# Summing the modulation vectors over the partitions: float32 turns by a column of ones, or two fp32r parts against a matrix of ones

## The edit

`turn` goes. For each of the 12 sums ScalarE rounds `acc` to an fp32r part `hi`, VectorE subtracts for the rest `lo`, and TensorE multiplies a 128 x 128 matrix of ones with `hi` and with `lo` (512 columns each) into the whole of bank 7, so that every partition holds all 512 sums. VectorE multiplies the bank with the identity, four times side by side, and reduces along the row, which keeps the number that belongs to each partition. The steps follow the last multiply of a sum by 2, 3, 5 and 7 pieces (merge) or 1, 2, 3 and 4 tiles (MLP). In the merge stage every eighth piece now has two multiplies, and a load is issued two pieces after its buffer's last use.

```diff
-    def turn(self, pe):
-        k, c = self.kernel, self.turns
-        pe.wait_ge(*k.ada_used.at(2 * c + 2))
-        for j in range(4):
-            ins = pe.matmul(k.bank[7][:, 4 * c + j:4 * c + j + 1], self.acc[:, c % 2, j * P:(j + 1) * P], k.ones[:, 0:1],
-                            start=True, stop=True)
-        ins.then_inc(*k.mod_turned.one())
-        self.turns += 1
+    def scalar(self, act, n):
...
+        while 2 <= self.loads < self.HALVES and self.half_done(self.loads - 2) <= n - 2:
+            self.load(act)
+        c = self.due(n, 0)
+        if c is not None:
+            act.wait_ge(*k.ada_used.at(2 * c + 2))
+            if c:
+                act.wait_ge(*k.mod_summed.at(c))
+            act.activation(self.hi, self.acc[:, c % 2, :], ACT.Copy).then_inc(*k.mod_first.one())
+    def tensor(self, pe, n):
...
+        c = self.due(n, 2)
+        if c is not None:
+            pe.wait_ge(*k.mod_second.at(c + 1))
+            if c:
+                pe.wait_ge(*k.mod_kept.at(c))
+            else:
+                pe.wait_ge(*k.mod_ones.at(1))
+            pe.matmul(k.bank[7], self.ones, self.hi, start=True, stop=False)
+            pe.matmul(k.bank[7], self.ones, self.lo[c % 2], start=False, stop=True)\
+              .then_inc(*k.mod_summed.one())
+    def vector(self, dve, n):
+        k = self.kernel
+        for _ in range(self.steps(n)):
+            if self.ops < self.HALVES * self.OPS:
+                self.multiply(dve)
+        c = self.due(n, 1)
+        if c is not None:
+            dve.wait_ge(*k.mod_first.at(c + 1))
+            acc = self.acc[:, c % 2, :]
+            dve.tensor_tensor(self.lo[c % 2], acc, self.hi.bitcast(F32), ALU.subtract).then_inc(*k.mod_second.one())
+        c = self.due(n, 3)
+        if c is not None:
+            dve.wait_ge(*k.mod_summed.at(c + 1))
+            own = self.acc[:, c % 2, :].rearrange("p (j q) -> p j q", j=4)
+            dve.tensor_tensor(own, k.bank[7].rearrange("p (j q) -> p j q", j=4),
+                              k.ident[:].unsqueeze(1).broadcast_to([P, 4, P]), ALU.mult).then_inc(*k.mod_row.one())
+            dve.wait_ge(*k.mod_row.all())
+            dve.tensor_reduce(k.mods[:, self.l, 4 * c:4 * c + 4], own, AX_X, ALU.add).then_inc(*k.mod_kept.one())
...
-        guest = Modulation(self, 0)
+        guest = Modulation(self, 0, lambda n: 2 if n % 8 == 7 else 1, (2, 3, 5, 7))
...
-        guest = Modulation(self, 1) if l == 0 else None
+        guest = Modulation(self, 1, lambda t: 2, (1, 2, 3, 4)) if l == 0 else None
```

More of the change, by code:

```diff
@@ L361, with __init__, due @@
     OPS = 4
-    def __init__(self, kernel, l):
+    def __init__(self, kernel, l, steps, lags):
         self.kernel, self.l = kernel, l
-        self.w, self.acc = kernel.take(2, 4, 512), kernel.take(2, 512)
-        self.source = kernel.a["ada_w_2"][l]
-        self.loads = self.ops = self.turns = 0
+        kernel.take(-kernel.top % 8)
+        self.w = kernel.take(2, 4, 512)
+        rounded = kernel.nc.alloc_sbuf_tensor_at(f"modulation_parts_{l}", [P, 1536 + P], F32R,
+                                                 offset=kernel.arena_at + 4 * kernel.top)
+        self.acc = kernel.take(2, 512)
+        self.lo = [rounded[:, 512 * b:512 * b + 512] for b in range(2)]
+        self.hi, self.ones = rounded[:, 1024:1536], rounded[:, 1536:1536 + P]
+        kernel.take(512 + P)
+        self.source = kernel.a["ada_w_2"][l]
+        self.loads = self.ops = 0
+        self.steps, self.lags = steps, lags
+        ops, self.last = 0, []
+        for n in itertools.count():
+            ops += steps(n)
+            while len(self.last) < self.HALVES // 2 and ops >= 8 * len(self.last) + 8:
+                self.last.append(n)
+            if len(self.last) == self.HALVES // 2:
+                break
+        self.end = self.last[-1] + max(lags) + 1
+    def due(self, n, what):
+        n -= self.lags[what]
+        return self.last.index(n) if n in self.last else None
     def load(self, eng):
@@ L386, in multiply @@
             if c >= 2:
-                dve.wait_ge(*k.mod_turned.at(c - 1))
+                dve.wait_ge(*k.mod_kept.at(c - 1))
             ins = dve.tensor_scalar(acc, self.w[:, half, j, :], by, None, ALU.mult)
@@ L396, in multiply @@
         self.ops += 1
-    def turn(self, pe):
-        k, c = self.kernel, self.turns
-        pe.wait_ge(*k.ada_used.at(2 * c + 2))
-        for j in range(4):
-            ins = pe.matmul(k.bank[7][:, 4 * c + j:4 * c + j + 1], self.acc[:, c % 2, j * P:(j + 1) * P], k.ones[:, 0:1],
-                            start=True, stop=True)
-        ins.then_inc(*k.mod_turned.one())
-        self.turns += 1
+    def scalar(self, act, n):
+        k = self.kernel
+        if n == 0:
+            act.activation(self.ones, k.ones[:], ACT.Copy).then_inc(*k.mod_ones.one())
+        while 2 <= self.loads < self.HALVES and self.half_done(self.loads - 2) <= n - 2:
[6 more added lines that the diff above has]
+            act.activation(self.hi, self.acc[:, c % 2, :], ACT.Copy).then_inc(*k.mod_first.one())
@@ new lines, in half_done @@
+    def half_done(self, q):
+        ops = 0
+        for n in itertools.count():
+            ops += self.steps(n)
+            if ops >= 4 * q + 4:
+                return n
+    def tensor(self, pe, n):
+        k = self.kernel
+        c = self.due(n, 2)
[8 more added lines that the diff above has]
+              .then_inc(*k.mod_summed.one())
@@ L409, in finish @@
         assert self.ops == 4 * self.HALVES
-        dve.wait_ge(*k.mod_turned.at(self.HALVES // 2))
+        dve.wait_ge(*k.mod_kept.at(self.HALVES // 2))
         b = PAR["ada_b_2"] + 48 * l
         mod = k.mods[:, l, :]
-        dve.tensor_tensor(mod, k.bank[7][:, 0:48], k.par[:, b:b + 48], ALU.add).then_inc(*k.mod_row.one())
+        dve.tensor_tensor(mod, mod, k.par[:, b:b + 48], ALU.add).then_inc(*k.mod_row.one())
         dve.wait_ge(*k.mod_row.all())
@@ L436, in __init__ @@
         self.arena = sb("arena", [P, ARENA])
+        self.arena_at = at
         def part(name, shape, offset):
@@ L479, in __init__ @@
         self.mod_row = Signal(nc, "mod_row_ready")
-        self.mod_turned = Signal(nc, "mod_turned")
+        self.mod_ones, self.mod_first = Signal(nc, "mod_ones_ready"), Signal(nc, "mod_first_part")
+        self.mod_second, self.mod_summed = Signal(nc, "mod_second_part"), Signal(nc, "mod_summed")
+        self.mod_kept = Signal(nc, "mod_kept")
         self.nc_pos = sb("positions", [P, NT], I32)
@@ L2075, in _ @@
                 for n in range(len(pieces) + PIECES):
-                    if guest and n >= 6 and (n - 6) % 4 == 0 and guest.loads < guest.HALVES:
-                        guest.load(act)
+                    if guest:
+                        guest.scalar(act, n)
                     if n < len(pieces):
@@ L2102, in _ @@
                             dve.wait_ge(*pe_done.at(n - PIECES + 1))
-                        if guest and guest.ops < guest.HALVES * guest.OPS:
-                            guest.multiply(dve)
+                        if guest:
+                            guest.vector(dve, n)
                         for j, (src, hi, lo) in enumerate(splits(n)):
@@ L2110, in _ @@
                 if guest:
+                    for n in range(len(pieces), guest.end):
+                        guest.vector(dve, n)
                     guest.finish(dve)
@@ L2116, in _ @@
                     tile = tiles[t]
-                    if guest and n >= 10 and (n - 10) % 8 == 0:
-                        guest.turn(pe)
+                    if guest:
+                        guest.tensor(pe, n)
                     if k0 == 0 and t >= NB:
@@ L2139, in _ @@
                         self.w.release(pe_done)
-                while guest and guest.turns < guest.HALVES // 2:
-                    guest.turn(pe)
+                for n in range(len(pieces), guest.end if guest else 0):
+                    guest.tensor(pe, n)
             @block.sync
@@ L2866, in _ @@
                         split(t + 1)
-                    if guest and t >= 3 and t % 2 and guest.loads < guest.HALVES:
-                        guest.load(act)
+                    if guest:
+                        guest.scalar(act, t)
                     if way == "up":
@@ L2899, in _ @@
                         split(t + 1)
-                    for _ in range(2 if guest and guest.ops < guest.HALVES * guest.OPS else 0):
-                        guest.multiply(dve)
+                    if guest:
+                        guest.vector(dve, t)
                     if way == "up":
@@ L2923, in _ @@
                     x = hs if way == "up" else us
-                    if guest and t >= 6 and (t - 6) % 4 == 0 and guest.turns < guest.HALVES // 2:
-                        guest.turn(pe)
+                    if guest:
+                        guest.tensor(pe, t)
                     if t >= NB:
@@ L2940, in _ @@
                     ins.then_inc(*pe_done.one())
```

(2 more changed lines are left out.)

## The computation

```python
mod = (cond @ ada_w[l] + ada_b[l])[:, None, :]     # l = 0, 1; 6 x 1024 numbers
```

## Where the time went without the edit

| | before |
|---|---|
| median of 3 runs | 2944.43 us (2943.77 to 2945.16) |
| profiled execution, its own time | 2940.19 us |
| its span | 2938.0 us |
| mean granted TensorE clock | 0.934 |
| PE busy | 2600.6 us (89%) |
| PEld (weight loads) busy | 2079.0 us (71%) |
| DVE (VectorE) busy | 1604.1 us (55%) |
| ACT (ScalarE) busy | 1048.4 us (36%) |
| the turns' matmuls, L402 | 192 records, 22.7 us busy, mean 239 ns |

### One profiled run, no edit

The page is one execution under the profiler, slowest core; times in us unless marked ns, Lnnn a source line. Parts: engine busy times, 40 slices in busy tenths (PEclk is TensorE's granted clock), DMA queues, the critical chain, the costliest instruction groups (busy, mean ns, idle before and its releaser), DMA issues. The chain is left out here.

```text
span 2938.0 us, 38023 instructions
## 1 busy us (share of the span) xinstructions
PE 2600.6 (89%) x15005; PEld 2079.0 (71%) x15005; DVE 1604.1 (55%) x3038; ACT 1048.4 (36%) x2150; POOL 21.9 (1%) x68
## 2 busy tenths in 40 slices
PE   6977687899929997989979999899979999799999
PEld 5875577688718756767758888677557777678887
DVE  5616666866465386453347665464765343354444
ACT  3225522422245364452232222254545432332221
POOL 0002000000000000000000000000000000000000
PEclk8996889899959998999989999999989999899999
DMA  4220020566312100213324554212002223222230
GB/s 145 76 57 1 13 54 3 169 192 210 121 38 86 58 30 15 81 26 89 104 95 173 187 190 139 86 58 86 29 1 67 55 70 104 86 86 86 87 114 29
DMA packets 212218, 249.56 MB, mean 85 GB/s; under 512 B 13295, under 2 KB 125898, under 8 KB 212042
## 3 DMA queue, kind: packets, MB, share of 16 engines
q1 hardware_dynamic: 178608, 194.22, 20.6%
q10 hardware_dynamic: 33434, 52.91, 5.5%
HBM read 243.70 MB, written 2.10 MB: 84 GB/s over the span
## 5 line engine op out<-in xcount | busy, mean ns | idle before, releaser
L2090 ACT ACTIVATE weights_hi<-weight_ring 128x512 fp32r<-128x512 f32 (+1 forms) x240 | 143.9, 602 | 435.8 <-PE bank L2131 410.4
L2107 DVE TENSOR_TENSOR weights_lo<-weight_ring,weights_hi 128x512 fp32r<-128x512 f32 (+1 forms) x240 | 156.0, 653 | 237.7 <-ACT weights_hi L2090 237.7
L2857 ACT ACTIVATE weights_hi<-weight_ring 128x1024 fp32r<-128x1024 f32 x128 | 135.3, 1057 | 265.5 <-PE bank L2938 264.7
L2131 PE MATMUL bank<-h_hi,weights_hi 128*128 128x512 f32 x512 | 210.4, 411 | 15.3 <-DVE h_lo L2107 8.7
L2938 PE MATMUL bank<-h_hi,weights_hi 128*128 128x512 f32 x512 | 204.3, 399 | 16.6 <-DVE h_lo L354 15.6
L2131 PE MATMUL bank<-h_lo,weights_hi 128*128 128x512 f32 x512 | 204.7, 400 | 0.0
L2938 PE MATMUL bank<-h_lo,weights_hi 128*128 128x512 f32 x512 | 203.9, 398 | 0.0
L2131 PE MATMUL bank<-h_hi,weights_lo 128*128 128x512 f32 x512 | 202.6, 396 | 0.0
L2938 PE MATMUL bank<-h_hi,weights_lo 128*128 128x512 f32 x512 | 201.2, 393 | 0.0
L2416 PE MATMUL bank<-chunk_hi,h_hi 128*128 128x512 f32 x448 | 184.8, 413 | 17.1 <-DVE h_lo L354 12.7
L2938 PE MATMUL bank<-hidden_hi,weights_hi 128*128 128x512 f32 x512 | 199.9, 390 | 0.0
(11 more groups left out here) (473 smaller groups left out, 5371.9 us busy)
## 6 DMA issues: line engine op xcount, KB each, us to landing
arena<-in_ada_w ACTq DMA_DIRECT2D x48, 1024.0 KB, 5.4
weight_ring<-in_w_in SPq DMA_DIRECT2D x21, 2048.0 KB, 7.6
weight_ring<-in_w_in SPq DMA_DIRECT2D x65, 512.0 KB, 5.3
weight_ring<-in_w_mlp_up SPq DMA_DIRECT2D x16, 2048.0 KB, 8.8
weight_ring<-in_w_mlp_down SPq DMA_DIRECT2D x16, 2048.0 KB, 8.1
weight_ring<-in_w_out SPq DMA_DIRECT2D x6, 2048.0 KB, 7.7
weight_ring<-in_w_in SPq DMA_DIRECT2D x10, 1024.0 KB, 6.6
weight_ring<-in_w_branch_a SPq DMA_DIRECT2D x16, 512.0 KB, 6.4
```

The lines of the kernel that those rows point to most:

```text
L2090: act.activation(hi, src, ACT.Copy).then_inc(*hi_done.one())
L2107: dve.tensor_tensor(lo, src, hi.bitcast(F32), ALU.subtract).then_inc(*lo_done.one())
L2131: ins = pe.matmul(out, ws[a_][:, n % PIECES, k - k0, :], tile["x"][b_][:, k, :], start=k + a_ + b_ == 0, stop=last[n] and k == k1 - 1 and ...
L2857: act.activation(ws[0][:, t % 2], src[t // 4][:, :, c % 4 * P:c % 4 * P + P], ACT.Copy)\
```

## Forecast, written ahead of the run

The prediction took TensorE to bound the merge stage and the first layer's MLP. Savings of 4.5 us (merge) and 5.4 us (MLP), summed to 10 us off 2944.4, gave 2934.5 us, range 2931 to 2942.

## Measured

The edit hardly moved the run time (-0.4%).

| | before | after |
|---|---|---|
| median | 2944.8 us (6 runs, 2943.77 to 2948.37) | 2933.44 us (6 runs, 2929.15 to 2938.28) |
| ratio | | 0.996, 95% interval 0.9947 to 0.9973 |
| profiled execution, its own time | 2940.19 us | 2933.49 us |
| its span | 2938.0 us | 2931.3 us |
| PE / DVE / ACT busy | 2600.6 / 1604.1 / 1048.4 us | 2591.5 / 1645.1 / 1062.1 us |

The account below looks back on a forecast made before the run.

Parts of the forecast that it names:

- TensorE is the bound, so its savings reach the end: Merge stage and layer 0's MLP: TensorE busy 215.60 of 217.00 and 312.92 of 315.00 us, so time spared comes off the end.
- A turn costs 0.91 us, a pair 0.46: At each sum on TensorE: four float32 matmuls cost 0.91 us, two fp32r matmuls 0.46, saving 0.45 us a sum.
- Merge stage, 4.5 us: Merge stage: 11 turns of 0.91 us removed, 12 pairs of 0.46 us added, saving 4.5 us.
- The term for the last turn: End of merge stage: the last turn runs beside VectorE's final addition and costs nothing; its successor among the tiles does cost.
- MLP, 5.4 us, with waits of TensorE put at nothing: First layer's MLP: 12 sums saving 0.45 us each, 5.4 us in all, with no standing wait expected.
- no standing wait from the lags of two to seven pieces: VectorE near 170 of 212 us in the merge stage; with these lags no standing wait was expected.
- The additions are about 2.1 us a sum for VectorE: Both stages, off the path: three VectorE operations a sum, some 0.69 us each, 2.1 us together, 25 us in each stage.
- The loads move one piece at most: Merge stage: loads shift by at most one piece, and the DMA share of 0.66 has room.
- The way to the other side: Merge stage: TensorE waits for VectorE's weight split, 1.4 us a sum, 17 us, giving 2951 us; slower by over 0.2%: chance 0.06.
- The sum of 10 us: Whole kernel: merge stage's 4.5 us and MLP's 5.4 us together, 10 us off 2944.4.

## Review

### Why the prediction was right

The main cause, shown: each of the 24 sums over the partitions now holds TensorE, the engine that the merge stage and layer 0's MLP both wait for, for 0.46 us (a pair of fp32r matmuls) and not for 0.91 (a turn of four float32 matmuls). With the turns put back in place of the pairs, and everything else of the change kept, the kernel took 2946.8 us against 2933.4 with the pairs and 2944.7 to 2944.8 before the change. With the pairs left out, so that nothing is summed over the partitions, it took 2915.8 us.

- **TensorE is the bound, so its savings reach the end: held.** Leaving out the merge stage's twelve pairs took that stage from 228.51 to 223.03 us, 0.457 us a pair, with VectorE's operations unchanged.
- **A turn costs 0.91 us, a pair 0.46: held.** In the trace with the turns put back each of the merge stage's twelve takes 0.90 us beyond the ordinary spacing of matmuls; each pair of the changed kernel takes 0.45 to 0.46. The trace records a turn as eight weight loads of 128 columns and eight matmuls of one column (before the change, PEld is TensorE's weight load):

```profile
571.08 1.08 PEld L402 LDWEIGHTS bank<-ones,arena 128*128 128x128 f32 x8
571.30 0.95 PE L402 MATMUL bank<-ones,arena 128*128 128x1 f32 x8
```

So the turn's 0.90 us is about 0.11 us a load; that the loads set its time is read from these rows, and no run varied it. By the Trainium skill, "TensorE: Matmul & The Clock Gate", section "LDWEIGHTS (loading the stationary operand)", a load takes the number of columns divided by 1.2 in ns, 107 ns for 128. The trace agrees within 6% (0.90 us / 8 = 113 ns). The same page of the Trainium skill, section "Back-to-back issue gap", gives 216 ns for an isolated matmul of 512 columns and 131 ns in a sustained stream of loads and matmuls. These fp32r matmuls start 228 ns apart in such a stream, nearer to the first figure; the second isn't reached here, and the measurement decides.

- **Merge stage, 4.5 us: mis-sized, 5.6 measured.** The term for the last turn held: before the change it ran beside VectorE's last additions and cost nothing, and with the turns at the new places, the last of them among the stage's matmuls, the stage was 1.1 us longer (235.2 against 234.1). What was missing is that a turn also slows the matmuls behind it, by some 0.1 us a turn (below).
- **MLP, 5.4 us, with waits of TensorE put at nothing: the price was right, the missing term was wrong.** The prediction expected no standing wait from the lags of two to seven pieces, which are the merge stage's; for the MLP's shorter lags it gave no reason. Pairs in place of turns are worth 370.94 - 365.46 = 5.5 us of the MLP, near the 5.4 of the sum. But VectorE's subtraction comes late for five of the twelve sums, all in rows of "up" tiles (those that VectorE evacuates with three operations), and each pair then costs 0.97 to 1.03 us and not 0.46. Moving the pair one tile later made the MLP 2.5 us shorter, and leaving out all of ScalarE's and VectorE's additions (with the turns) made it 2.9 us shorter. So the MLP gave 3.4 and not 5.4 us. Shares of busy time had hidden it: 185 of 315 us busy on VectorE before the change seemed ample. What counts is the order in an "up" tile: VectorE reaches the modulations' operations only after the last tile's squares and the next weight split, does two multiplies (1.53 us), and in the one traced closely has the subtraction done 0.4 us after TensorE could have used it.
- **The additions are about 2.1 us a sum for VectorE: held** (684 + 688 + 687 ns), and in the merge stage, measured with the turns, they cost nothing: 235.19 us with them and 235.22 without.
- **The loads move one piece at most: wrong, and it cost nothing that shows.** With nine multiplies in eight pieces the merge stage's buffers come free ever earlier; the last of its 24 loads is issued ten pieces earlier in the kernel's order. In the traces that is 210.0 us after the stage's first matmul before the change (737.00 - 527.05) and 180.6 us after it now (711.59 - 531.00); before, then after:

```profile
737.00 0.37 ACTq L375 DMA_DIRECT2D arena<-in_ada_w  x1
```

```profile
711.59 0.37 ACTq L398 DMA_DIRECT2D arena<-in_ada_w  x1
```

The DMA share stayed at 0.66 (545 to 762 us), and TensorE doesn't wait there (next point).

- **The way to the other side, TensorE waiting for VectorE's weight split in the merge stage: didn't happen.** From 545 to 760 us, nearly the whole stage, the trace has no wait of TensorE for any engine.

The sum of 10 us is near the 11.4 us measured partly by luck: two misses, +1.1 and -2.0 us, offset each other. In the two traces the touched stages gave 9.0 us; the other 2.4 us have no cause in them, and the medians' interval is 8 to 16 us.

### What to carry to other kernels

A float32 matmul with one moving column still pays for loading 128 x 128 stationary values, here twice; where TensorE is the bound, turn such a reduction around so that a constant is stationary and the data move, and let idle engines make the rounded parts. Check a guest's lags by the busiest kind of tile and not by the stage's share of busy time: here one more tile of lag was worth 2.5 us in the stage. For changes of a few us, cut the trace at events around the touched stages; the totals scattered by 10 us.

### What the hardware showed that was not expected

In the merge stage the matmuls behind a float32 turn start further apart for a while. From the timeline of the merge stage before, the second matmul behind a turn, and the one 24 matmuls later:

```profile
572.44 0.39 PE L2131 MATMUL bank<-h_lo,weights_hi 128*128 128x512 f32 x1
...
578.03 0.39 PE L2131 MATMUL bank<-hidden_lo,weights_hi 128*128 128x512 f32 x1
```

And after the change, the second matmul behind a pair and the one 24 later:

```profile
578.23 0.40 PE L2202 MATMUL bank<-h_lo,weights_hi 128*128 128x512 f32 x1
...
583.71 0.40 PE L2202 MATMUL bank<-h_lo,weights_hi 128*128 128x512 f32 x1
```

5.59 against 5.48 us, 233 against 228 ns a matmul. Averaged over the merge stage's sums, the starts behind a turn are 233 ns apart in the first dozen, 232 in the second, 229 to 230 in the third and 228.5 from the fourth on, at a granted clock of 1.00; behind a pair they are 228 to 229 throughout. That is some 0.12 us a turn, or 1.4 us in the stage, and accounts for what the stage gained beyond the turns' own time (5.6 against 4.5 us; 6.7 against 5.4 between the kernel with the turns put back and the changed one).

In the MLP it is another pattern, and not the turns' alone. In rows of "down" tiles the starts are 226.7 ns apart, and an interruption slows only the tile behind it. In rows of "up" tiles, from the second such row on, they are 229.0 ns apart until the stream is interrupted, and then mostly 231 to 233.5 ns up to the row's end. First and last matmul of a tile (24 matmuls, 23 steps): ahead of a turn, before the change; the third tile behind that turn; and, after the change, a tile behind a pair that had not waited:

```profile
1630.59 0.39 PE L2938 MATMUL bank<-h_hi,weights_hi 128*128 128x512 f32 x1
...
1635.86 0.39 PE L2938 MATMUL bank<-h_hi,weights_lo 128*128 128x512 f32 x1
...
1648.17 0.40 PE L2938 MATMUL bank<-h_hi,weights_hi 128*128 128x512 f32 x1
...
1653.54 0.39 PE L2938 MATMUL bank<-h_hi,weights_lo 128*128 128x512 f32 x1
```

```profile
1830.28 0.40 PE L3008 MATMUL bank<-h_hi,weights_hi 128*128 128x512 f32 x1
...
1835.65 0.39 PE L3008 MATMUL bank<-h_hi,weights_lo 128*128 128x512 f32 x1
```

They take 5.27, 5.37 and 5.37 us, or 229, 233.5 and 233.5 ns a step. One late pair, at 1632 us, left its row at 229.0 until the next. With the pairs left out every "up" row but the first stays at 229.0 ns; the first, which begins with waits of TensorE for VectorE, has 233.5. That difference is the 1.3 us of the MLP that the pairs' own time and waits don't account for when they are left out. Why an interruption should do this is open in both stages: no run tried a cause.
